# A hybrid SSD and attention encoder layer on 8 cores: two gate units and the SSD scale moved into the key stage, one wait put a stage later, the first pair's loads spread, and two load blocks swapped

## The chip, the cores and the metric

The kernel runs on the 8 cores of one Trainium2 chip, one program on all cores and one launch. A core has TensorE for matrix products (PE, and PEld for its weight loads), VectorE (DVE), ScalarE (ACT), GpSimd (POOL), SyncE (SP, which here only issues transfers), and 16 DMA engines. The cores do not talk to each other. The metric is the device time in microseconds of the slowest core.

## The reference

One layer for two sequences of 1024 and 2048 positions, all in f32. Cut to what matters:

```python
h = rms_norm(x, norm_in)
q, k, v, z_attn, z_ssd, xbc, dt_f, dt_b = split(h @ w_in)
xs, b, c = split(silu(depthwise_conv(xbc) + bias))
y = ssd_scan(xs, dt_f, b, c) + flip(ssd_scan(flip(xs), flip(dt_b), flip(b), flip(c))) + d_skip * xs
y_ssd = rms_norm(y * silu(z_ssd), norm_ssd)
o = mixture of three dilated window attentions of rotary(q), rotary(k), v   # (128,1) (512,4) (2048,16)
y_attn = o * silu(z_attn)
x = x + concat(y_ssd, y_attn) @ w_out
y = rms_norm(x, norm_f)
```

The factor of the norm of y_ssd, one number for each position, is called the SSD scale below; silu(z_attn) is the attention gate.

## The kernel before, in words

Each core owns 416 consecutive positions of one sequence and computes for them alone. It needs h for the whole sequence (2048 slots, its own first), since the keys, the values and the states of the scan come from everywhere; so it computes those projections itself. A product in f32 is three passes: h and each weight tile are split into a high and a low part, and h_hi*w_hi, h_lo*w_hi and h_hi*w_lo are added. A **unit** is one weight tile of 128 columns (one pair of heads, or 128 channels). A unit of keys runs over 5 segments of slots (four of 416 and one of 384); units of q and of the gates run over the first segment alone, 24 matmuls of 416 columns. Each of these runs is a **group**.

The program is five stages. Each is a block with a queue of instructions for every engine, and no engine goes on to the next block before all have ended theirs.

- `channel_phase`: the norm of x, h, dt, and the units of B, x, C and the SSD gate (zs), with convolution and states of the scan on VectorE and ScalarE; then eight units of the attention gate, za0 to za7, each of them 24 matmuls, a Silu on ScalarE into one of two buffers (L412) and a store to memory (L379). A string (L176) sets the order of the units. Four groups before the end SyncE loads the first weights of the next stage.
- `value_phase`: v for all slots on TensorE in 128 ticks, copied by ScalarE into one of two `staged` tiles (L1000) and stored (L882, the last of a quarter twice, L885), and between them the SSD output of each pair. At its end ScalarE makes the SSD scale from the sum of squares, by Ln (L1049) and Exp (L1051), each behind a load of its function table, and SyncE waits until the stores of v have landed (L947).
- `key_phase`: 16 units, q0, k0, q1, k1 and so on up to k7, q7; the names k0 and so on are those of the pairs. For each group ScalarE copies the product out of PSUM into one of two `plain` tiles (L1355), SyncE issues four transfers that swap the halves of the heads (L1277, SBUF to SBUF), VectorE multiplies by cosine and sine (L1369, L1371) and adds (L1377), ScalarE puts a second copy in another order (L1330, L1337), and SyncE stores. Before a new unit, ScalarE converts its weights to the high part (L162) and GpSimd makes the low part (L166); SyncE fetches weights (L153) two units ahead. PSUM holds four groups. ScalarE's queue runs, for each group: the weights of the next unit (if it is the first group of a unit), the copy of this group, the reordering of the group before. When unit k4 begins, SyncE issues the loads of the first pair's tiles for the next stage in one go: two masks, and the k and q tiles of pair 0 (`first_pair_load`, L1217 to L1225, 6 transfers, 2445 KB).
- `window_phase`: for each of the 8 pairs scores, softmax and weighted sums. SyncE's queue is `load_v(0)` (12 transfers, 2160 KB, 512-byte rows in part), `load_kq(1)` (4 transfers, 1888 KB), and then for each pair p `load_kq(p + 2)`, which waits for the scores of pair p, and `load_v(p + 1)`. TensorE begins with all scores of pair 0, and then for each pair runs transposes, into which the scores of the next pair are put: the first part of the scores of pair p + 1 comes after four transposes of pair p (L1558), and the first use of the values of pair p (`weigh_near`, L1606) a few microseconds later.
- `output_phase`: the last product, the residual and the norm. The SSD scale is used here.

## Time and profile before

| | |
|---|---|
| runs shown, us | 1314.73, 1297.41 (the median), 1223.35 |
| the profiled execution, us | 1227.54 |
| its span, slowest core (5) | 1225.7 us |
| spans of the 8 cores | 1205.9 to 1225.7 us |
| PE busy | 1121.7 us, 92% |
| DVE, ACT, POOL busy | 634.2, 484.1, 223.4 us |
| moved by DMA | 149.36 MB, 122 GB/s in the mean |

How to read it: the span is from the first to the last instruction of a core; the device time has some microseconds around it (1227.54 against 1225.7). Shares of busy time are averages over five stages with different limits. A row of the timeline has the start in us from the span's start, the length, the engine and the line, and in brackets how long the engine had been idle before it and what released it. PE's rows overlap a little, since matmuls are pipelined.

### The profile page before, as it was taken

To read this page: it belongs to the slowest core of one execution; us is meant where nothing else is said; L and a number is where in the kernel's file an instruction comes from. 1 tells how busy PE (TensorE), PEld (TensorE's weight loads), DVE (VectorE), ACT (ScalarE), POOL (GpSimd) and SP (SyncE) were. 2 spreads that over 40 slices of the span, in tenths; PEclk is the share of its full clock that TensorE was granted. 3 is DMA by queue.
4 is the path that set the end of the run, shared out by engine and by line. 5 is a ranking of instruction groups with operands and counts; after the bars stand their busy time and mean duration, and the time that the engine had idled before them with its cause. 6 is when DMAs were issued, how large, how long until landed. Compare 5 with 4: busy or idle time off the path is not lost. (4 is left out here: it accounts for less than half of the span.)

```text
span 1225.7 us, 20822 instructions; the slowest of 8 cores (1205.9 to 1225.7 us)
## 1 busy us (share of the span) xinstructions
PE 1121.7 (92%) x8454; PEld 1016.9 (83%) x8454; DVE 634.2 (52%) x1100; ACT 484.1 (39%) x979; POOL 223.4 (18%) x128
## 2 busy tenths in 40 slices
PE   3789999999999889999999899998995799996997
PEld 2679999999999879898989799998994577775775
DVE  4564855556466614455654035544443455665733
ACT  6564342323223233343433233333334356562312
POOL 1003221011012441323131111211100000003630
PEclk9898999999999899999999899998997889997999
DMA  6332211110012356353535245555535795823611
GB/s 178 107 97 73 92 63 33 39 36 29 32 36 68 109 166 181 92 164 98 160 88 164 93 126 162 180 177 200 166 104 161 236 273 159 243 89 111 199 35 56
DMA packets 99846, 149.36 MB, mean 122 GB/s; under 512 B 13055, under 2 KB 79791, under 8 KB 97575
## 3 DMA queue, kind: packets, MB, share of 16 engines
q1 hardware_dynamic: 99751, 148.03, 40.0%
q8 instruction: 67, 1.10, 0.4%
q14 instruction: 28, 0.23, 0.1%
HBM read 100.79 MB, written 37.11 MB: 113 GB/s over the span
## 5 line engine op out<-in xcount | busy, mean ns | idle before, releaser
L1145 PE MATMUL value_out<-value_hi,h_hi 128*128 128x256 f32 x512 | 150.2, 293 | 3.5 <-ACT value_hi L994 3.5
L1145 PE MATMUL value_out<-value_lo,h_hi 128*128 128x256 f32 x512 | 144.0, 281 | 0.3 <-POOL value_lo L953 0.3
L1145 PE MATMUL value_out<-value_hi,h_lo 128*128 128x256 f32 x512 | 143.7, 281 | 0.0
L166 POOL TENSOR_TENSOR chan_w_lo<-chan_w_raw,chan_w_hi 128x1024 fp32r<-128x1024 f32 x28 | 79.9, 2856 | 341.6 <-ACT chan_w_hi L162 341.6
L112 PE MATMUL chan_out<-h_hi,chan_w_hi 128*128 128x416 f32 (+2 forms) x544 | 119.0, 361 | 1.3 <-ACT chan_w_hi L162 1.3
L112 PE MATMUL chan_out<-h_hi,chan_w_lo 128*128 128x416 f32 (+2 forms) x544 | 114.1, 352 | 0.1
L112 PE MATMUL chan_out<-h_lo,chan_w_hi 128*128 128x416 f32 (+2 forms) x544 | 114.0, 352 | 0.0
L1145 PEld LDWEIGHTS value_out<-value_hi,h_hi 128*128 128x128 f32 x512 | 96.6, 189 | 10.4 <-issue 6.1
L112 PEld LDWEIGHTS chan_out<-h_lo,chan_w_hi 128*128 128x128 f32 x544 | 102.0, 190 | 0.6
L112 PEld LDWEIGHTS chan_out<-h_hi,chan_w_hi 128*128 128x128 f32 x544 | 99.9, 192 | 3.1 <-issue 1.8
L112 PEld LDWEIGHTS chan_out<-h_hi,chan_w_lo 128*128 128x128 f32 x544 | 101.1, 188 | 1.6 <-POOL chan_w_lo L166 0.5
L1145 PEld LDWEIGHTS value_out<-value_hi,h_lo 128*128 128x128 f32 x512 | 96.7, 189 | 2.6 <-issue 2.6
L1145 PEld LDWEIGHTS value_out<-value_lo,h_hi 128*128 128x128 f32 x512 | 96.7, 189 | 0.5 <-POOL value_lo L953 0.5
L1371 DVE TENSOR_TENSOR key_by_sin<-key_swapped,key_table 128x416 f32<-128x416 f32 (+1 forms) x48 | 40.4, 841 | 104.9 <-DMA key_swapped<-key_plain 104.8
L112 PE MATMUL key_out<-h_hi,key_w_hi 128*128 128x416 f32 (+1 forms) x384 | 82.7, 359 | 11.3 <-ACT key_w_hi L162 11.3
L1844 POOL TENSOR_TENSOR out_w_lo<-out_raw,out_w_hi 128x1024 fp32r<-128x1024 f32 x16 | 41.1, 2592 | 242.1 <-ACT out_w_hi L1854 242.1
L112 PEld LDWEIGHTS key_out<-h_hi,key_w_hi 128*128 128x128 f32 x384 | 73.4, 194 | 12.6 <-ACT key_w_hi L162 6.2
L112 PE MATMUL key_out<-h_lo,key_w_hi 128*128 128x416 f32 (+1 forms) x384 | 80.4, 352 | 0.0
L112 PE MATMUL key_out<-h_hi,key_w_lo 128*128 128x416 f32 (+1 forms) x384 | 79.5, 349 | 0.0
L627 DVE TENSOR_TENSOR chan_xw<-chan_tr,chan_weight 104x512 f32<-104x512 f32 (+1 forms) x32 | 22.0, 689 | 99.3 <-PE chan_tr L720 91.9
L112 PEld LDWEIGHTS key_out<-h_lo,key_w_hi 128*128 128x128 f32 x384 | 72.5, 191 | 0.8
L112 PEld LDWEIGHTS key_out<-h_hi,key_w_lo 128*128 128x128 f32 x384 | 71.3, 188 | 0.6
(257 smaller groups left out, 2075.5 us busy)
## 6 DMA issues: line engine op xcount, KB each, us to landing
chan_w_raw<-w_tiles SPq DMA_DIRECT2D x28, 512.0 KB, 3.9
s_v<-value_staged SPq DMA_DIRECT2D x36, 256.0 KB, 3.0
s_k_by<-key_k SPq DMA_DIRECT2D x8, 1152.0 KB, 5.3
key_swapped<-key_plain SPq DMA_DIRECT2D x160, 52.0 KB, 2.0
all_carry<-w_tiles SPq DMA_DIRECT2D x16, 512.0 KB, 6.5
win_v<-s_v SPq DMA_DIRECT2D x8, 1024.0 KB
out_raw<-w_out SPq DMA_DIRECT2D x16, 512.0 KB, 3.5
value_rows<-s_rows SPq DMA_DIRECT2D x32, 169.0 KB
```

The lines of the kernel that those rows point to most:

```text
L112: last = nc.tensor.matmul(out, w[:, k, :], columns(h[:, k, :]), start=start and k == 0, stop=stop and k == KT - 1)
L166: self.nc.gpsimd.tensor_tensor(self.lo[n % 2][:, :, :], self.raw[n % 2][:, :, :], self.hi[n % 2][:, :, :].bitcast(F32), ALU.subtract).then ...
L627: nc.vector.tensor_tensor(xw[nth % 2][0:n, :, :].rearrange("p j (h d) -> p j h d", d=DH), tr[number % 2][0:n, :].rearrange("p (j h d) -> p ...
L1145: last = nc.tensor.matmul(bank, h[:, k, cut], w[:, k, :], start=k == 0 and w is hi and h is h_hi and i % 2 == 0, stop=k == KT - 1 and w is ...
L1371: nc.vector.tensor_tensor(by_sin[:, 0:n], swapped[m % 2][:, 0:n], table[:, 1, at:at + n], ALU.mult).then_inc(sin_done, 1)
L1844: nc.gpsimd.tensor_tensor(w_lo[n % cut_ring][:, :], raw[n % raw_ring][:, :], w_hi[n % cut_ring][:, :].bitcast(F32), ALU.subtract).then_inc ...
```

## The change

Five edits.

1. Two units of the attention gate, za6 and za7, leave the end of the channel stage and become the last two units of the key stage, behind q7. There they use the key stage's weight ring, PSUM banks and `plain` tiles; their Silu and stores go with them.
2. At the end of the value stage ScalarE only copies the sum of squares out of PSUM into `scale`; Ln and Exp, in place on that tile, run in the key stage after the reordering that follows the copy of group 4 (the fourth segment of k0).
3. The wait for the landing of the value stores goes from the end of the value stage to the end of the key stage. The two `staged` tiles and the two semaphores are therefore allocated outside the value stage.
4. The loads of the first pair's tiles go out one behind the swap of each group, from the first group of k4 on, and the load of `k_by` is cut in four, so that there are 9.
5. In the window stage `load_kq(1)` is issued ahead of `load_v(0)`.

The core of the diff:

```diff
-    order = "dt0 B0 zs0 zs1 zs2 zs3 zs4 zs5 x0 zs6 x1 x2 x3 B1 x4 x5 x6 x7 C0 C1 zs7 za0 za1 za2 za3 za4 za5 za6 za7"
+    order = "dt0 B0 zs0 zs1 zs2 zs3 zs4 zs5 x0 zs6 x1 x2 x3 B1 x4 x5 x6 x7 C0 C1 zs7 za0 za1 za2 za3 za4 za5"
...
-                sp.wait_ge(zs_stored[i], 16 * PAIRS)
+                sp.wait_ge(zs_stored[i], 16 * (PAIRS - 1))
...
+V_QUARTERS, V_TOGETHER = 4, 4
+V_TILES = SLOTS // P
+V_SETS = V_QUARTERS * V_TILES // V_TOGETHER
+def value_stores(n):
+    return sum(2 if m // 2 % (V_TILES // V_TOGETHER) == V_TILES // V_TOGETHER - 1 and m % 2 else 1 for m in range(n % 2, n, 2))
...
-        staged = [mem.sbuf(f"staged{i}", [P, 2, width]) for i in range(2)]
...
-        stored = mem.ring("stored", 2)
...
-            for i in range(2):
-                sp.wait_ge(stored[i], 16 * halves_stored(2 * sets + i))
...
-            nc.scalar.activation(from_left[:, :], sq_ps[:, 0:OWN], ACT.Ln, scale=1.0 / D, bias=c["eps"][:, :]).then_inc(logged, 1)
-            act.wait_ge(logged, 1)
-            nc.scalar.activation(scale[:, :], from_left[:, :], ACT.Exp, scale=-0.5).then_inc(rooted, 1)
-            act.wait_ge(rooted, 1)
+            nc.scalar.copy(scale[:, :], sq_ps[:, 0:OWN])
...
-def first_pair_load(sp, t_in, scratch, first, first_in):
-    rows = slice(0, P)
-    sp.dma_start(first["mask_a"][:, :, :].rearrange("p b k -> p (b k)"), t_in["mask_a"]).then_inc(first_in, 16)
-    sp.dma_start(first["mask_b"][:, :], t_in["mask_b"]).then_inc(first_in, 16)
-    sp.dma_start(first["k_near"][:, :], scratch["k_near"][rows, :]).then_inc(first_in, 16)
-    sp.dma_start(first["k_by"][:, :, :].rearrange("p r k -> p (r k)"), scratch["k_by"][rows, :]).then_inc(first_in, 16)
-    sp.dma_start(first["q_near"][:, :], scratch["q_near"][rows, :]).then_inc(first_in, 16)
-    sp.dma_start(first["q_by"][:, :], scratch["q_by"][rows, :]).then_inc(first_in, 16)
-def key_phase(nc, t_in, h_hi, h_lo, scratch, first, first_in, carry, key_in):
+FIRST_LOADS = 9
+def first_pair_load(sp, t_in, scratch, first, first_in, n):
+    rows, k_by = slice(0, P), scratch["k_by"].rearrange("p (r k) -> p r k", k=KB_W)
+    fours = [(first["k_by"][:, r:r + 4, :], k_by[0:P, r:r + 4, :]) for r in range(0, 16, 4)]
+    to, of = [(first["mask_a"][:, :, :].rearrange("p b k -> p (b k)"), t_in["mask_a"]), (first["mask_b"][:, :], t_in["mask_b"]),
+              (first["k_near"][:, :], scratch["k_near"][rows, :]), *fours,
+              (first["q_near"][:, :], scratch["q_near"][rows, :]), (first["q_by"][:, :], scratch["q_by"][rows, :])][n]
+    sp.dma_start(to, of).then_inc(first_in, 16)
+def key_phase(nc, c, t_in, h_hi, h_lo, scratch, first, first_in, carry, key_in, scale, value_stored):
...
+    units += [Unit("za", j, W_ZA + j) for j in (PAIRS - 2, PAIRS - 1)]
...
-    rotated = list(turns)
+    rotated = [number for number in turns if groups[number][0].kind != "za"]
...
+            spread_from = next(n for n in rotated if groups[n][0].kind == "k" and groups[n][0].j == PAIRS // 2)
             for number, (unit, g) in enumerate(groups):
                 if g == 0:
                     weights.fetch(sp, unit.number + 2)
-                    if unit.kind == "k" and unit.j == PAIRS // 2:
-                        sp.wait_ge(natural_stored, 16 * natural_stores(turns[unit.groups[0] - 1]))
-                        sp.wait_ge(ordered_stored, 16)
-                        sp.wait_ge(q_stored, 16)
-                        first_pair_load(sp, t_in, scratch, first, first_in)
-                swap(number)
-                if number >= 1:
+                if number == spread_from:
+                    sp.wait_ge(natural_stored, 16 * natural_stores(turns[number] - 1))
+                    sp.wait_ge(ordered_stored, 16)
+                    sp.wait_ge(q_stored, 16)
+                if number in rotated:
+                    swap(number)
+                if 0 <= number - spread_from < FIRST_LOADS:
+                    first_pair_load(sp, t_in, scratch, first, first_in, number - spread_from)
+                if number - 1 in rotated:
                     store(number - 1)
-            store(len(groups) - 1)
+                if unit.kind == "za":
+                    sp.wait_ge(taken, number + 1)
+                    sp.dma_start(scratch["za"][unit.j * P:(unit.j + 1) * P, :], plain[turns[number] % 2][:, :]).then_inc(za_stored, 16)
             sp.wait_ge(natural_stored, 16 * natural_stores(len(rotated)))
             sp.wait_ge(ordered_stored, 16 * PAIRS)
             sp.wait_ge(q_stored, 16 * PAIRS)
+            for i in range(2):
+                sp.wait_ge(value_stored[i], 16 * value_stores(2 * V_SETS + i))
+            sp.wait_ge(za_stored, 16 * 2)
...
-                nc.scalar.copy(plain[m % 2][:, 0:n], out[number % 4][:, 0:n]).then_inc(taken, 1)
-                if number >= 1:
+                if unit.kind == "za":
+                    nc.scalar.activation(plain[m % 2][:, :], out[number % 4][:, 0:OWN], ACT.Silu).then_inc(taken, 1)
+                else:
+                    nc.scalar.copy(plain[m % 2][:, 0:n], out[number % 4][:, 0:n]).then_inc(taken, 1)
+                if number - 1 in rotated:
                     order(number - 1)
-            order(len(groups) - 1)
+                if number == 4:
+                    nc.scalar.activation(scale[:, :], scale[:, :], ACT.Ln, scale=1.0 / D, bias=c["eps"][:, :]).then_inc(logged, 1)
+                    act.wait_ge(logged, 1)
+                    nc.scalar.activation(scale[:, :], scale[:, :], ACT.Exp, scale=-0.5).then_inc(rooted, 1)
...
+            load_kq(1)
             load_v(0)
-            load_kq(1)
...
-                    pe.wait_ge(kq_in[u], 16 * (KQ_LOADS * (p // 2 + 1) + (0 if u else 2)))
+                    pe.wait_ge(kq_in[u], 16 * (KQ_LOADS * (p // 2 + 1) + (0 if u else FIRST_LOADS - KQ_LOADS)))
...
-            dve.wait_ge(first_in, 16 * (KQ_LOADS + 2))
+            dve.wait_ge(first_in, 16 * FIRST_LOADS)
...
+            staged = [hidden.enter_context(nc.sbuf_tensor(f"staged{i}", [P, 2, 2 * P], F32, side="right")) for i in range(2)]
+            value_stored = mem.ring("value_stored", 2)
+            value_phase(nc, c, t_in, h_hi, h_lo, keep, scratch, scale, carry, value_in, key_in, staged, value_stored)
```

ScalarE (ACT) at the end of the value stage; `value_sq_ps` is the sum of squares, `key_w_hi` the first work of the key stage. Before:

```order
L1000 COPY value_staged<-value_out 128x512
L1000 COPY value_staged<-value_out 128x512
L1049 ACT_TABLE_LOAD
L1049 ACTIVATE all_scale<-value_sq_ps,all_eps 128x416
L1051 ACT_TABLE_LOAD
L1051 ACTIVATE all_scale<-all_scale 128x416
L819 UNCONDITIONAL_BRANCH
L1321 UNCONDITIONAL_BRANCH
L162 CAST key_w_hi<-all_carry 128x1024
```

and now, with the place in the key stage where the functions went:

```order
L1001 COPY staged<-value_out 128x512
L1001 COPY staged<-value_out 128x512
L1050 COPY all_scale<-value_sq_ps 128x416
L828 UNCONDITIONAL_BRANCH
L1331 UNCONDITIONAL_BRANCH
L162 CAST key_w_hi<-all_carry 128x1024
```

```order
L1347 COPY key_k<-key_done 128x26x16
L1372 ACT_TABLE_LOAD
L1372 ACTIVATE all_scale<-all_scale,all_eps 128x416
L1374 ACT_TABLE_LOAD
L1374 ACTIVATE all_scale<-all_scale 128x416
L1368 COPY key_plain<-key_out 128x384
L1347 COPY key_k<-key_done 128x26x16
L162 CAST key_w_hi<-all_carry 128x1024
```

The two table loads and the two functions stand no longer ahead of the stage's end, but between two groups of k0, and a weight conversion (L162, that of k1) comes soon behind them.

SyncE (SP) in the key stage where unit k4 begins (`all_carry<-w_tiles` is a fetch of weights, `key_swapped` the swap of a group). Before:

```order
L153 DMA all_carry<-w_tiles 128x1024
L1220 DMA all_first_mask_a<-mask_a 104x928
L1221 DMA all_first_mask_b<-mask_b 128x360
L1222 DMA all_first_k_near<-s_k_near 128x544
L1223 DMA all_first_k_by<-s_k_by 128x2304
L1224 DMA all_first_q_near<-s_q_near 128x416
L1225 DMA all_first_q_by<-s_q_by 128x512
L1277 DMA key_swapped<-key_plain 32x416 x4
```

and now:

```order
L153 DMA all_carry<-w_tiles 128x1024
L1279 DMA key_swapped<-key_plain 32x416 x4
L1225 DMA all_first_mask_a<-mask_a 104x928
L1287 DMA s_q_near<-key_done 128x416
L1294 DMA s_q_by<-key_q 128x512
L1279 DMA key_swapped<-key_plain 32x416 x4
L1225 DMA all_first_mask_b<-mask_b 128x360
L1291 DMA s_k_near<-key_done 128x416
L1279 DMA key_swapped<-key_plain 32x416 x4
L1225 DMA all_first_k_near<-s_k_near 128x544
```

Six transfers stood ahead of the swap of k4's first segment; now one stands behind it, and one behind each of the next eight swaps.

SyncE at the end of the key stage and the start of the window stage, as it is now:

```order
L153 DMA all_carry<-w_tiles 128x1024
L1279 DMA key_swapped<-key_plain 32x416 x4
L1291 DMA s_k_near<-key_done 128x64
L1298 DMA s_k_by<-key_k 128x2304
L1287 DMA s_q_near<-key_done 128x416
L1294 DMA s_q_by<-key_q 128x512
L1317 DMA s_za<-key_plain 128x416 x2
L1246 UNCONDITIONAL_BRANCH
L1478 UNCONDITIONAL_BRANCH
L1488 DMA win_k_near<-s_k_near 128x544
L1489 DMA win_k_by<-s_k_by 128x2304
```

The first row is the fetch of za7's weights, and it stands ahead of the swap of q7; the stores of q7 are no longer the last ones of the stage, and the window stage begins with the keys of pair 1, where it began with the values of pair 0.

## Rows read from the trace of the kernel before

**Rows 1.** Spans and mean granted clock: the slowest core and the next.

```profile
core 5: 1225.7 us, clock 0.960
...
core 2: 1219.6 us, clock 0.967
```

**Rows 2.** Timeline, value to key: start, length, engine, line, [idle before <- releaser].

```profile
695.81 1.28 ACT L1049 ACT_TABLE_LOAD   x1
...
699.02 0.55 ACT L1051 ACTIVATE all_scale<-all_scale 128x416 f32<-128x416 f32 x1
700.03 1.99 ACT L162 CAST key_w_hi<-all_carry 128x1024 fp32r<-128x1024 f32 x2 [0.46 <-PEq L819]
...
696.22 0.49 SPq L885 DMA_DIRECT2D s_v<-value_staged  x1
...
701.13 3.14 PE L112 MATMUL key_out<-h_hi,key_w_hi 128*128 128x416 f32 x8 [5.96 <-ACT key_w_hi L162]
```

**Rows 3.** Timeline, key stage: ACT behind group 4, PE at k1's start.

```profile
726.85 0.94 ACT L1337 COPY key_k<-key_done 128x416 f32<-128x416 f32 x1 [0.51 <-DVE key_done L1377]
...
732.12 1.05 ACT L162 CAST key_w_hi<-all_carry 128x1024 fp32r<-128x1024 f32 x1
...
734.39 1.70 PE L112 MATMUL key_out<-h_hi,key_w_hi 128*128 128x416 f32 x8
```

**Rows 4.** Timeline, key stage: first and last of the six loads, and what followed.

```profile
821.15 0.34 SPq L1220 DMA_DIRECT2D all_first_mask_a<-mask_a  x1
...
824.08 0.48 SPq L1225 DMA_DIRECT2D all_first_q_by<-s_q_by  x1
...
835.16 0.59 DVE L1371 TENSOR_TENSOR key_by_sin<-key_swapped,key_table 128x416 f32<-128x416 f32 x1 [10.20 <-DMA key_swapped<-key_plain]
...
840.66 1.68 PE L112 MATMUL key_out<-h_hi,key_w_lo 128*128 128x416 f32 x8
847.69 3.11 PE L112 MATMUL key_out<-h_hi,key_w_hi 128*128 128x416 f32 x8 [5.35 <-ACT key_w_hi L162]
850.60 2.15 PE L112 MATMUL key_out<-h_lo,key_w_hi 128*128 128x416 f32 x8
```

**Rows 5.** Timeline, end of the key stage and start of the window stage.

```profile
922.00 2.36 SPq L1277 DMA_DIRECT2D key_swapped<-key_plain  x4
...
924.29 1.68 PE L112 MATMUL key_out<-h_hi,key_w_lo 128*128 128x416 f32 x8
...
932.51 0.32 SPq L1292 DMA_DIRECT2D s_q_by<-key_q  x1
...
936.08 3.43 PE L1528 MATMUL win_sc<-all_first_k_near,all_first_q_near 64*104 64x232 f32 x16 [10.11 <-PEq L1245]
```

**Rows 6.** Timeline, end of the channel stage and SP's first issue behind it.

```profile
447.53 1.67 PE L112 MATMUL chan_out<-h_lo,chan_w_hi 128*128 128x416 f32 x8
...
449.04 1.69 PE L112 MATMUL chan_out<-h_hi,chan_w_lo 128*128 128x416 f32 x8
...
453.81 0.32 SPq L916 DMA_DIRECT2D value_b_own<-s_bc  x1
```

**Rows 7.** Timeline, key stage: a fetch of weights, and the conversion that waits for it.

```profile
759.98 0.51 SPq L153 DMA_DIRECT2D all_carry<-w_tiles  x1
...
767.05 1.05 ACT L162 CAST key_w_hi<-all_carry 128x1024 fp32r<-128x1024 f32 x1 [2.10 <-DMA all_carry<-w_tiles]
```

**Rows 8.** Timeline, window stage, pair 0: PE, and SP's first load of keys.

```profile
944.60 0.43 SPq L1472 DMA_DIRECT2D win_k_near<-s_k_near  x1
...
947.78 1.63 PE L1558 MATMUL win_tr<-all_mats,win_p_a 104*104 104x104 f32 x8 [2.78 <-ACT win_pt L1457]
...
957.28 1.88 PE L1528 MATMUL win_sc<-win_k_near,win_q_near 64*104 64x232 f32 x8 [7.87 <-DMA win_q_by<-s_q_by]
...
962.66 1.66 PE L1606 MATMUL win_o_ps<-win_pt,win_v 128*64 128x104 f32 x32
```

**Rows 9.** Busy time by stretch; the last three columns: clock, DMA share, GB/s.

```profile
975.10:990.10 15.00, 14.25 (x208) 11.34 (x204) 10.33 (x42) 8.51 (x28) 0.00 (x0) 1.00 0.95 281
```

More of the change, by code:

```diff
@@ L809, in _, with value_phase @@
                     turn(past, seg, nth) if what == "turn" else add_state(past, seg)
-def value_phase(nc, c, t_in, h_hi, h_lo, keep, scratch, scale, carry, value_in, key_in):
-    quarters, width, tiles, together = 4, 2 * P, SLOTS // P, 4
-    sets = quarters * tiles // together
+V_QUARTERS, V_TOGETHER = 4, 4
[3 more added lines that the diff above has]
+    return sum(2 if m // 2 % (V_TILES // V_TOGETHER) == V_TILES // V_TOGETHER - 1 and m % 2 else 1 for m in range(n % 2, n, 2))
+def value_phase(nc, c, t_in, h_hi, h_lo, keep, scratch, scale, carry, value_in, key_in, staged, stored):
+    quarters, width, tiles, together, sets = V_QUARTERS, 2 * P, V_TILES, V_TOGETHER, V_SETS
     ticks, period = sets * KT, 14
@@ L857, in value_phase @@
             "left_done", "right_done", "joined", "y_steps", "y_done", "y_stored")
[L858 removed]
+        squared, summed = mem.sems("squared", "summed")
         block = stack.enter_context(nc.Block())
@@ L864, in pair_at @@
             return p if rest == 0 and 0 <= p < PAIRS else None
-        def halves_stored(n):
-            return sum(2 if m // 2 % (tiles // together) == tiles // together - 1 and m % 2 else 1 for m in range(n % 2, n, 2))
         @block.sync
@@ L998, in take @@
                 act.wait_ge(out_ready, n + 1)
-                act.wait_ge(stored[n % 2], 16 * halves_stored(n))
+                act.wait_ge(stored[n % 2], 16 * value_stores(n))
                 nc.scalar.copy(staged[n % 2][:, :, :], out[n % 4][:, :].rearrange("p (i n) -> p i n", i=2)).then_inc(taken, 1)
@@ L1257, in key_phase @@
         natural_stored, ordered_stored, q_stored = mem.sems("natural_stored", "ordered_stored", "q_stored")
+        za_stored, logged, rooted = mem.sems("za_stored", "logged", "rooted")
         block = stack.enter_context(nc.Block())
@@ L1933, in build @@
             channel_phase(nc, c, t_in, h_hi, h_lo, keep, scratch, carry_tile[:, :], value_in)
-            value_phase(nc, c, t_in, h_hi, h_lo, keep, scratch, scale, carry, value_in, key_in)
+            staged = [hidden.enter_context(nc.sbuf_tensor(f"staged{i}", [P, 2, 2 * P], F32, side="right")) for i in range(2)]
+            value_stored = mem.ring("value_stored", 2)
+            value_phase(nc, c, t_in, h_hi, h_lo, keep, scratch, scale, carry, value_in, key_in, staged, value_stored)
             first = {name: mem.sbuf(f"first_{name}", shape) for name, shape in
@@ L1938, in build @@
             first_in = mem.sem("first_in")
-            key_phase(nc, t_in, h_hi, h_lo, scratch, first, first_in, carry, key_in)
+            key_phase(nc, c, t_in, h_hi, h_lo, scratch, first, first_in, carry, key_in, scale, value_stored)
         mix_attn, mix_ssd = (mem.sbuf(n, [P, PAIRS, OWN]) for n in ("mix_attn", "mix_ssd"))
```

1 line of the change is left out of this document (removed).

## The prediction, made blind

> **What bounds the kernel now.** I read the busy shares first: PE is busy for 92% of the span, so in most of it only fewer PE cycles would help, and this change removes none. So I looked for the stretches in which PE stands still: PE's waits, longest first, then the timeline around each wait that lies near a line of the diff. Four of them are touched. (1) Between the value and the key stage PE idles 5.96 us; the reader is to see in [rows 2] that ScalarE works on the SSD scale until 699.57, and that the key stage begins 0.46 us behind that. (2) In [rows 4] six loads go out within 3.4 us, a swap behind them makes VectorE wait 10.20 us, and PE then waits 5.35 us for a weight conversion that stands behind that swap's result in ScalarE's queue. (3) At the end of the key stage PE idles 10.11 us [rows 5], while the last segment is rotated, reordered and stored. (4) In pair 0 of the window stage PE waits 7.87 us for the keys of pair 1 [rows 8], whose first load was issued at 944.60, 8.6 us into the stage. Each is a wait that PE makes up for nowhere later, and so each is worth its length to the end, less what takes its place.
>
> The sum is made against the profiled execution, 1227.54 us (span 1225.7, core 5). It lies 70 us below the median shown, 1297.41, and 4 above the lowest run, 1223.35; what I forecast is an execution like the profiled one.
>
> **Value to key.** Before, ScalarE's end is at 699.02 + 0.55 = 699.57 [rows 2]. Now it has, from 695.81 on, where the first table load stood, one copy of 128x416 (0.6 at most, by the Exp of that size, 0.55) and is ready at 696.4. SyncE no longer waits for the stores; its last issue ends at 696.22 + 0.49 = 696.71, and is the later of the two. With the same 0.46 of handover the key stage begins at 697.2 in place of 700.03: **2.9 us**. Bounds: 2.4, if the handover takes as much again; 3.2, if SyncE's last issue doesn't hold it (696.4 + 0.46). PE starts at half clock either way: its first eight matmuls take 3.14 us in [rows 2], against 1.69 at full clock [rows 6], and I count no gain there. The stores that are still under way are waited for over 200 us later, at no cost; they now stand in the queues ahead of the rotation table's load, whose user, VectorE, has PSUM's four groups as slack.
>
> **Ln and Exp in the key stage.** The block that moves took 699.57 - 695.81 = 3.8 us. In [rows 3] ScalarE's reordering before that place ends at 726.85 + 0.94 = 727.79, so it would end at 731.5; then come the copy of the last segment (0.5), the reordering (0.9) and k1's conversion (1.05), which ends near 734.0. PE needs it at 734.39. So 0.4 us is left of the 1.2 us that there are now (732.12 + 1.05 = 733.17): **no cost**, bounds 0 and 1.
>
> Here a rule speaks against the change. In the trace the load costs 1.28 us, and the function starts right behind it [rows 2]. The Trainium skill, ScalarE: Activation LUTs, section What ACT_TABLE_LOAD costs, counts about 2.66 us for each switch with its drain, and asks to batch calls by table set, while this change makes four switches (Ln, Exp, a Silu, and the window's Exp) of two. By that figure the sum would be about 2 us worse. The trace shows no such drain.
>
> **The gate units.** They are 24 matmuls each, three blocks of eight that start 1.51 us apart (447.53, 449.04 [rows 6]): 4.53 us. The channel stage loses 9.06 us, because PE runs there without a gap and the stage ends 453.81 - 450.73 = 3.1 us behind PE's last matmul, whichever unit is last; VectorE's last work for that stage (the states) ends before the unit that is now the last. The key stage gains the same 9.06. What changes is its tail. Before, PE ends at 924.29 + 1.68 = 925.97, and the next stage's PE begins 10.1 us later. Now q7's rotation, reordering and stores run beside za6 and za7, and behind za7 stand a Silu, a store and its landing, as at the end of the channel stage: 3.1 us. That is 7.0 us. Against it stands the fetch of za7's weights, which SyncE issues behind the swap of k7's last segment, at 922.00 + 2.36 = 924.4 [rows 5]. The slowest such fetch took 767.05 - 759.98 = 7.1 us [rows 7]; I take 6.0 as usual, since the other conversions hardly waited. The conversion (1.05) is then ready at 931.4; PE needs it at 925.97 + 4.53 = 930.5 and waits 0.9. Sum **6.1 us**, bounds 5.0 (a fetch of 7.1) and 7.0 (no wait). The Exp table of the window stage is loaded while ScalarE waits for PE's first scores, 3.43 us of PE [rows 5].
>
> **First pair's loads.** The wait and its clock cost 847.69 - (840.66 + 1.51) = 5.5 us of start, then 3.11 - 1.69 and 2.15 - 1.69, 1.9 us, at half clock [rows 4]: 7.4. Now each load (up to 377 KB) stands behind the swap of its own group and is 4.5 us ahead of the next. A fetch of weights, 512 KB, stands right ahead of a swap in every unit without PE waiting for it. SyncE's work for a group grows from some 3 us (2.36 for four swap transfers [rows 5], one store) to 3.5 of 4.53. So I take all of it, **7.4 us**; bounds 4 (some loads still push the chain) and 7.4.
>
> **Keys of pair 1 first.** PE has ended its transposes at 947.78 + 1.63 = 949.41 [rows 8], 13.4 us into the stage. Keys issued first, 1888 KB, are there by 8 or 9 us. So PE goes on at 949.41 in place of 957.28, 7.87 us. But the first use of the values comes 962.66 - 957.28 = 5.4 us behind that, now 18.8 us into the stage. When do the values land, issued second? In [rows 9] keys and then values of a later pair go out from 975.1 on, 4048 KB or 4.15 MB; 15.0 us at 281 GB/s move 4.2 MB. So 15 to 17 us, 2 us to spare. I take **7.4 us**, with half a microsecond for the next pair's keys that share the queues. Bounds: 7.9, and 0, if the values come 26.6 us into the stage, as late as they are used now. What is late next in the pair is then the chain of transposes and copies, as in every later pair.
>
> **Sum:** 2.9 + 0 + 6.1 + 7.4 + 7.4 = 23.8; 1227.5 - 23.8 = **1203.7 us**, 1.9% less. Its own range is 1200 to 1208.
>
> **The rivals.** *Better (1198):* [rows 1] show core 5 6.1 us above the next core. The time is that of the slowest core, and if the excess of core 5 is of that one execution, up to 6 us more go. Against it: some core is always the slowest.
>
> *The values become the late ones (1208 to 1211):* the later transfers run among the earlier ones, and the values land after 18.8 us. Were they as late as both blocks together are now (21.2 us, when PE's wait for the keys ends [rows 8]), 2.5 us of the gain go; at 26.6 us all 7.4. For it: the transfers of this start took 21.2 us, where [rows 9] has 15.
>
> *The spread loads still hold up swaps (1207 to 1211):* the conversion of a k unit's weights has only 1.2 us to spare [rows 3], so a swap that lands over 1.2 us late just ahead of it makes PE wait. With half of the present loss the gain falls by 3.7, with all of it by 7.4.
>
> *The table loads are dear (1206):* if each of the two switches in the key stage cost twice the row's 1.28 us, the block would end 2.6 us later, k1's conversion 2.2 us behind PE's need [rows 3], and PE would wait: 1203.7 + 2.2. This is the direction of the rule of the Trainium skill, ScalarE: Activation LUTs, told above. Against it, the function follows its load without a gap [rows 2].
>
> *Slower (1239):* each of the nine loads delays its swap so far that PE waits 2 us, and each wait brings the 1.9 us at half clock that [rows 4] show: 9 x 3.9 = 35 us in place of the 7.4, and with the other 16.4 us gained the time is 1227.5 + 35 - 7.4 - 16.4 = 1239. It decides from 24 us of lost PE time on, 2.7 us a load. Against it stands the 10.20 us wait of VectorE for six loads at once, which cost PE one wait, not one a group.
>
> *The change doesn't do what it says:* the stage could be held by something behind the scale, as the landing of the stores. But the same edit moves that wait away too, so nothing is left there that I can name. No chance of its own.
>
> **Chances.** All four gains 0.52; better 0.18; late values 0.13; held swaps 0.11; table loads 0.03; slower 0.03. The predicted time is 1203.7. Faster by over 2% means below 1203.0, about what a measurement of this kernel can tell from no change: all of "better" and somewhat under half of the first case, 0.43. Within 2%: 0.55. Slower by over 2% needs 1252, beyond any mechanism that I can price: 0.02. The range takes in better, the first case and most of the two late ones: 1196 to 1211.
>
> **What would show it.** Right: key stage's first PE work 2.9 us sooner after the last value matmul; no PE wait in k4 to k6; PE in za7 at most 1 us after za6, and 3.1 us from za7 to the window stage; scores of pair 1 right behind the transposes, and no wait at the first use of values. Wrong: a new PE wait in front of L1606 or its equal, one in front of k1, or waits one unit behind the spread loads.

## The result, and the profile after

The changed kernel took 1219.97 us (median of 20 executions, 1205.39 to 1307.98) beside 1235.82 for the kernel before (20 executions on the same chip). The ratio is 0.9857, 95% interval 0.9815 to 0.9898; a second series gave 0.9868 (0.9825 to 0.9911). So it is 1.3 to 1.4% faster, 16 to 17.5 us where 23.8 were forecast, and the median lies 9 us above the range. The median counts twelve executions in which two or more cores ran at a lower clock (0.83 to 0.955; the other eight took 1205.39 to 1211.08 us), the ratios leave out nine of the twelve, and since the first profile was such a one (cores 4 to 7 at 0.943 to 0.955), the rows below are of a second profile of the same kernel, of 1211.38 us. From its cores, for [rows 1], the slowest two and the fastest:

```profile
core 1: 1209.4 us, clock 0.969
core 2: 1193.6 us, clock 0.973
...
core 6: 1209.6 us, clock 0.965
```

Where the time went is seen stage by stage. A stage is taken from its first to its last PE instruction on each core's timeline; the table has the means of eight cores (before: of two profiles, of 1227.54 and 1226.07 us).

| stretch, us | before | changed | difference | forecast |
|---|---|---|---|---|
| start to the end of the channel stage | 444.2 | 433.6 | -10.6 | -9.1 |
| value stage | 240.5 | 242.6 | +2.0 | 0 |
| gap from value to key stage | 6.3 | 3.4 | -3.0 | -2.9 |
| key stage | 225.6 | 232.9 | +7.3 | +2.6 |
| gap from key to window stage | 10.2 | 3.4 | -6.8 | -7.0 |
| window stage, to the output's first matmul | 186.2 | 183.7 | -2.5 | -7.4 |
| output | 90.6 | 90.6 | 0 | 0 |

Both gaps came as forecast, and the channel stage is 1.5 us shorter than that. Some 4.7 us are missing in the key stage, 4.9 in the window stage and 2.0 in the value stage. One profile is one execution, and this one is the longest of its kind: in the seven profiles on record with this key stage it takes 230.4 to 232.9 us, in the six with this window stage 181.3 to 183.7. So 2.2 to 4.7 and 2.5 to 4.9 us are missing there. All rows now come from core 1, to be read against [rows 2, 3, 5]; first, the timeline from the value to the key stage and at k1's start, ScalarE and PE:

```profile
681.79 0.51 ACT L1050 COPY all_scale<-value_sq_ps 128x416 f32<-128x416 f32 x1
683.29 1.99 ACT L162 CAST key_w_hi<-all_carry 128x1024 fp32r<-128x1024 f32 x2 [0.99 <-PEq L828]
...
684.39 3.14 PE L112 MATMUL key_out<-h_hi,key_w_hi 128*128 128x416 f32 x8 [3.12 <-ACT key_w_hi L162]
...
710.06 1.56 PE L112 MATMUL key_out<-h_hi,key_w_hi 128*128 128x384 f32 x8
...
713.44 1.28 ACT L1372 ACT_TABLE_LOAD   x1
714.74 0.65 ACT L1372 ACTIVATE all_scale<-all_scale,all_eps 128x416 f32<-128x416 f32 x1
715.40 1.28 ACT L1374 ACT_TABLE_LOAD   x1
716.69 0.55 ACT L1374 ACTIVATE all_scale<-all_scale 128x416 f32<-128x416 f32 x1
717.15 0.46 ACT L1368 COPY key_plain<-key_out 128x384 f32<-128x384 f32 x1
...
718.24 1.06 ACT L162 CAST key_w_hi<-all_carry 128x1024 fp32r<-128x1024 f32 x1
```

PE's wait is 3.12 us in place of 5.96. The block in the key stage takes 3.8 us, the price that the prediction moved over, and the function follows its load at once. It starts 3.38 us behind PE's first matmul of k0's last segment (710.06). On this core PE waits 0.47 us for k1; seven of the eight cores wait at all, two of them 1.03 and 1.14 us, 0.45 in the mean.

The key stage's loss lies in units k5 and k6, whose first matmuls wait for their weights' conversion on every core (1.16 and 1.96 us in the mean, 0.55 to 2.34). Core 1, by engine: ScalarE, VectorE and SyncE ahead of k5, then PE at k5 and k6:

```profile
826.81 0.91 ACT L1347 COPY key_k<-key_done 128x416 f32<-128x416 f32 x1 [0.82 <-DVE key_done L1393]
827.54 1.04 ACT L162 CAST key_w_hi<-all_carry 128x1024 fp32r<-128x1024 f32 x1
...
821.98 0.59 DVE L1387 TENSOR_TENSOR key_by_sin<-key_swapped,key_table 128x416 f32<-128x416 f32 x1 [1.69 <-DMA key_swapped<-key_plain]
824.11 0.59 DVE L1393 TENSOR_TENSOR key_done<-key_by_cos,key_by_sin 128x416 f32<-128x416 f32 x1 [1.54 <-DMA s_k_near<-key_done]
...
820.63 0.57 SPq L1225 DMA_DIRECT2D all_first_k_near<-s_k_near  x1
821.24 0.43 SPq L1291 DMA_DIRECT2D s_k_near<-key_done  x1
821.77 2.37 SPq L1279 DMA_DIRECT2D key_swapped<-key_plain  x4
...
828.72 1.76 PE L112 MATMUL key_out<-h_hi,key_w_hi 128*128 128x416 f32 x8 [1.26 <-ACT key_w_hi L162]
...
857.81 3.08 PE L112 MATMUL key_out<-h_hi,key_w_hi 128*128 128x416 f32 x8 [1.91 <-ACT key_w_hi L162]
860.68 1.95 PE L112 MATMUL key_out<-h_lo,key_w_hi 128*128 128x416 f32 x8
```

The reader is to see a store (821.24) issued right behind a load (820.63): VectorE waits 1.54 us for its landing before it may overwrite its tile, and 1.69 for the swap before it. ScalarE's reordering stands behind VectorE's result, and the conversion behind the reordering, which starts 1.2 us too late for PE. At 857.81 half clock follows (3.08 and 1.95 us in place of 1.69 twice). Both waits and their half clock, 3.1 and some 1.6 us, add up to the missing 4.7.

The window stage on core 1's timeline, SyncE and then PE, to be read against [rows 5, 8]:

```profile
922.24 0.33 SPq L1488 DMA_DIRECT2D win_k_near<-s_k_near  x1
...
933.52 2.72 SPq L1515 DMA_DIRECT2D win_za<-s_za  x1
936.35 1.44 SPq L1488 DMA_DIRECT2D all_first_k_near<-s_k_near  x1
...
971.36 0.43 SPq L1523 DMA_DIRECT2D all_mix_ssd<-s_mix  x1
...
914.47 1.76 PE L112 MATMUL key_out<-h_hi,key_w_hi 128*128 128x416 f32 x8 [0.98 <-ACT key_w_hi L162]
...
922.27 3.05 PE L1544 MATMUL win_sc<-all_first_k_near,all_first_q_near 64*104 64x232 f32 x16 [3.01 <-PEq L1246]
...
935.13 1.88 PE L1544 MATMUL win_sc<-win_k_near,win_q_near 64*104 64x232 f32 x8
...
943.07 2.98 PE L1622 MATMUL win_o_ps<-win_pt,win_v 128*64 128x104 f32 x32 [1.96 <-DMA win_za<-s_za]
...
979.36 1.41 PE L1648 MATMUL win_o_ps<-win_pt,win_v 128*64 128x26 f32 x41
982.08 0.88 PE L1648 MATMUL win_o_ps<-win_pt,win_v 128*64 128x26 f32 x23 [1.32 <-issue]
```

And its busy time by stretch, as in [rows 9] (last three columns: clock, DMA share, GB/s):

```profile
922.27:925.27 3.00, 3.00 (x16) 2.29 (x16) 1.37 (x8) 1.90 (x4) 0.00 (x0) 0.57 0.10 16
925.27:943.07 17.80, 12.96 (x129) 8.13 (x128) 9.84 (x43) 11.56 (x42) 0.00 (x0) 0.78 0.98 272
```

The scores of pair 1 start right behind the transposes, without a wait for keys. But the values end 20.8 us into the stage (19.8 in the mean of the cores, before 25.7; forecast 18.8). By then 272 x 17.8 = 4842 kB and 48 more have moved, 4.9 MB; keys and values are 4.15. So nearly 0.75 MB of transfers issued from 936.35 on went in between, and the first 3 us moved next to nothing. The wait has a price behind it: the granted clock is 0.50 of full speed from 945 to 950 us,

```profile
945.00:950.00 5.00, 5.00 (x33) 4.46 (x30) 2.20 (x11) 0.72 (x2) 0.00 (x0) 0.50 0.97 273
```

and from the first use of the values in pair 0 to that in pair 1 it takes 24.06 us here, 24.06 and 21.58 on the two other cores that wait over 1.9 us for values, and 20.04 on the other five (1.2 us more in the mean than before). Then comes a second loss: in pair 1 PE stands still 1.32 us after 41 of 64 matmuls of one line, waiting for nothing that the profile shows ("issue"). Seven of eight cores have this gap with over 0.5 us (0.72 to 1.94); in the two profiles of before three and two of eight have it (0.85 to 1.37), among them core 5:

```profile
994.92 1.41 PE L1632 MATMUL win_o_ps<-win_pt,win_v 128*64 128x26 f32 x41
997.33 0.88 PE L1632 MATMUL win_o_ps<-win_pt,win_v 128*64 128x26 f32 x23 [1.00 <-issue]
```

Pair 1 takes 22.9 us in the mean of the cores in place of 21.3.

### The profile page after: what moved, and what is told of

It reads as the page before. It is cut to its first block and busy times, and to the rows that moved or that the text cites. A ratio compares the mean times of both kernels' runs of the same rounds, so it can differ in the third digit from the quotient of the medians.

```text
span 1224.2 us, 20830 instructions; the slowest of 8 cores (1196.0 to 1224.2 us)
## 1 busy us (share of the span) xinstructions
PE 1144.6 (94%) x8454; PEld 1035.6 (85%) x8454; DVE 628.6 (51%) x1100; ACT 485.7 (40%) x982; POOL 222.3 (18%) x128
## 5 line engine op out<-in xcount | busy, mean ns | idle before, releaser
L1143 PE MATMUL value_out<-value_hi,h_hi 128*128 128x256 f32 x512 | 156.8, 306 | 3.4 <-ACT value_hi L995 3.4
L1143 PE MATMUL value_out<-value_lo,h_hi 128*128 128x256 f32 x512 | 150.2, 293 | 0.3 <-POOL value_lo L954 0.3
L1143 PE MATMUL value_out<-value_hi,h_lo 128*128 128x256 f32 x512 | 150.1, 293 | 0.0
L166 POOL TENSOR_TENSOR chan_w_lo<-chan_w_raw,chan_w_hi 128x1024 fp32r<-128x1024 f32 x26 | 74.7, 2873 | 330.4 <-ACT chan_w_hi L162 330.4
L1143 PEld LDWEIGHTS value_out<-value_hi,h_hi 128*128 128x128 f32 x512 | 104.7, 204 | 11.1 <-issue 7.3
L1143 PEld LDWEIGHTS value_out<-value_hi,h_lo 128*128 128x128 f32 x512 | 104.8, 205 | 3.0 <-issue 3.0
L1143 PEld LDWEIGHTS value_out<-value_lo,h_hi 128*128 128x128 f32 x512 | 104.9, 205 | 0.5 <-POOL value_lo L954 0.5
L112 PE MATMUL key_out<-h_lo,key_w_hi 128*128 128x416 f32 (+1 forms) x400 | 84.9, 355 | 0.0
L166 POOL TENSOR_TENSOR key_w_lo<-all_carry,key_w_hi 128x1024 fp32r<-128x1024 f32 x18 | 43.9, 2439 | 187.0 <-ACT key_w_hi L162 187.0
L112 PEld LDWEIGHTS key_out<-h_lo,key_w_hi 128*128 128x128 f32 x400 | 76.3, 193 | 0.9
```

Of the source, the lines that this page charges most:

```text
L112: last = nc.tensor.matmul(out, w[:, k, :], columns(h[:, k, :]), start=start and k == 0, stop=stop and k == KT - 1)
L166: self.nc.gpsimd.tensor_tensor(self.lo[n % 2][:, :, :], self.raw[n % 2][:, :, :], self.hi[n % 2][:, :, :].bitcast(F32), ALU.subtract).then ...
L1143: last = nc.tensor.matmul(bank, h[:, k, cut], w[:, k, :], start=k == 0 and w is hi and h is h_hi and i % 2 == 0, stop=k == KT - 1 and w is ...
```

## The experiments

Differences in us below are of the ratios to the kernel before, times 1226. The interval of the changed kernel's own ratio, 0.9868, is 5.3 us to either side, so by time alone no single edit to it is told apart from it; only the kernel with all repairs is. What the single edits show is read from waits and stages, as means of eight cores. Edits are against the changed kernel, unless said otherwise.

**The changed kernel itself**, for comparison with the next three.

> The changed kernel unaltered, run beside the other three of this group, so that their differences are read against it on the same chip. Expected: a ratio to the kernel before of 0.986 (1.4% less), the same two PE waits for a conversion in units k5 and k6 (about 0.8 and 1.8 us), a wait of 0 to 3 us for the values of pair 0, and on some cores a gap of 1 to 3 us in PE's instruction stream in pair 1.

0.9868 (0.9825 to 0.9911); its rows are those above.

**Values first again** (last edit undone).

```diff
-            load_kq(1)
             load_v(0)
+            load_kq(1)
```

> The changed kernel with the last edit alone undone: values of pair 0 are issued in front of the keys of pair 1 again. Theory (the values became the late ones, and the transfers behind them share the queues): keys first is worth only some 2.5 us, so this is 2 to 4 us slower than the changed kernel. Rival (the 7.4 us of the prediction are gained, and something else in the window stage costs 5 us whatever the order): 7 us slower. In the trace PE should wait 4 to 8 us for q_by of pair 1, and the first use of the values should come 24 to 26 us into the stage in place of 20.

0.9886 (0.9866 to 0.9907): 2.2 us slower, not told apart from zero by the intervals, but the window stage says it: 188.1 us in place of 181.3 to 183.7, and on core 1

```profile
940.84 1.88 PE L1544 MATMUL win_sc<-win_k_near,win_q_near 64*104 64x232 f32 x8 [10.39 <-DMA win_q_by<-s_q_by]
```

The edit is worth 4.4 to 6.8 us in its stage as it stands, not 7.4. The key stage's waits at k5 and k6 are there here too, but sum to 2.2 us in the mean in place of 3.1, which shows how much they move from one execution to the next.

**The loads in a burst again.**

```diff
-                if 0 <= number - spread_from < FIRST_LOADS:
-                    first_pair_load(sp, t_in, scratch, first, first_in, number - spread_from)
 ... (at number == spread_from, ahead of its swap)
+                    for n in range(FIRST_LOADS):
+                        first_pair_load(sp, t_in, scratch, first, first_in, n)
```

> The changed kernel with all nine loads of the first pair again in one burst at the start of unit k4, ahead of the swap. Theory (the spread loads brought back only part of the burst's loss, since two conversions still come late by 0.8 and 1.8 us): one PE wait of 5 to 6 us with 2 us at half clock behind it, in place of 2.6 us of waits, so 4 to 5 us slower than the changed kernel. Rival (the spread gains all of the 7.4 us, the waits in k5 and k6 are of another origin and stay): 7 us slower, and the waits of 0.8 and 1.8 us are still there.

0.9911 (0.9883 to 0.9939): 5.3 us slower, not told apart. One wait of 6.2 to 9.6 us (mean 7.55) at k5, none at k6; on core 3:

```profile
833.34 3.12 PE L112 MATMUL key_out<-h_hi,key_w_hi 128*128 128x416 f32 x8 [7.78 <-ACT key_w_hi L162]
```

The key stage is 4.8 us longer (237.75 against 232.9, and 7.3 against the lowest, 230.4). So the spread gains 5 to 7 us over a burst of the same nine and leaves a loss of its own: the waits at k5 and k6 belong to the loads. The burst of nine costs more than the burst of six did, 7.55 us of waiting against 6.3 in the two profiles of before.

**The SSD half's load four pairs later.**

```diff
-                if p == 1:
+                if p == 5:
                     sp.dma_start(mix_ssd[:, :, :], ...).then_inc(ssd_in, 16)
```

> The changed kernel with the load of the 1664 KB of the SSD half moved from behind the loads of pair 2 and the values of pair 2 to four pairs later. Theory (the gap in PE's instruction stream in pair 1, 1.4 and 3.2 us on two cores of die 0, comes while all DMA queues are full): with less to move there the gap goes and the time falls by 1 to 3 us. Rival (keys and values alone fill the queues at that moment): the gaps stay and the time is the same within 1 us.

0.9830 (0.9807 to 0.9852): 4.7 us faster, more than expected, but not told apart; the window stage takes 181.0 us. The gap is gone from pair 1 on all eight cores and stands in pair 5 on four, at the same line. Core 6, SyncE and PE:

```profile
1040.88 0.45 SPq L1523 DMA_DIRECT2D all_mix_ssd<-s_mix  x1
...
1051.69 0.53 PE L1648 MATMUL win_o_ps<-win_pt,win_v 128*64 128x26 f32 x11 [3.06 <-issue]
```

It begins 7.75 us behind that load's issue (1051.69 - 3.06 - 1040.88), on core 1 above 9.4 us. The gap follows this load, not the pair.

**The nine loads in calmer places.**

```diff
-            spread_from = next(n for n in rotated if groups[n][0].kind == "k" and groups[n][0].j == PAIRS // 2)
+            spread_from = next(n for n in rotated if groups[n][0].kind == "k" and groups[n][0].j == 2)
+            calm = [n for n in rotated if n >= spread_from and groups[n][0].kind == "k" and groups[n][1] in (0, 1)]
...
-                if 0 <= number - spread_from < FIRST_LOADS:
-                    first_pair_load(sp, t_in, scratch, first, first_in, number - spread_from)
+                if number in calm[:FIRST_LOADS]:
+                    first_pair_load(sp, t_in, scratch, first, first_in, calm.index(number))
```

> The changed kernel with its nine single loads at other places: one behind the swap of the first and of the second segment of k2, k3, k4, k5 and of the first of k6, so that three or more segments without a load follow before the next weight conversion. Theory (the waits left in k5 and k6, 1.2 and 2.0 us on the mean of the eight cores, come because loads stand in the three segments ahead of a conversion whose slack is 1.2 us): both waits go, PE waits nowhere over 0.5 us between 800 and 870, the key stage is 3 to 4 us shorter, the time 2 to 4 us less. Rival (any load costs its swap the same wherever it stands): waits of 0.5 to 2 us at each of k3 to k7, and the time the same or longer.

0.9847 (0.9821 to 0.9873): 2.6 us faster, not told apart, and the key stage takes 229.2 us, 1.2 to 3.8 less than in the seven profiles of the changed key stage. No core waits for k5; five of eight still wait for k6, by 0.7 to 1.3 us. PE's waits from 690 us to the last unit, core 1 of the changed kernel (k1, k5 and k6) and then core 2 of this one (k1 alone), in total, times, longest:

```profile
PE key_out L112 <- ACT key_w_hi L162: 3.6, 3, 1.9
```

```profile
PE key_out L112 <- ACT key_w_hi L162: 0.9, 1, 0.9
```

Place decides, not number: three segments without a load are enough for the chain to catch up, nearly.

**Later loads held until the values have landed.**

```diff
             for p in range(PAIRS):
+                if p == 0:
+                    sp.wait_ge(v_in[0], 16 * (V_LOADS + 1))
                 load_kq(p + 2)
```

> The changed kernel in which the loads of pair 2's keys and pair 1's values, at the start of the window stage, are issued only when the values of pair 0 have landed. Theory (the values of pair 0 are late because later transfers share the queues with them): the first use of the values comes 17 to 18.5 us into the stage on every core, without the waits of up to 4 us, and the time falls by 1 to 2 us. Rival (the queues move 4.05 MB no sooner, or the loads held back are late next): the waits stay, or one of 2 us and more for keys or values comes one pair later, and the time is the same or longer.

0.9860 (0.9836 to 0.9883): 1.0 us faster, not told apart; the window stage takes 179.3 us, 2.0 to 4.4 less. The first use of the values comes 17.0 to 18.8 us into the stage (mean 17.9, against 19.2 to 20.0 in the eight other profiles with keys first and no hold), with no wait over 1.4; two cores wait 1.07 and 0.88 us for the next pair's values. So the values were late because of what was issued behind them, and 18.8 was a fair forecast without it. The gap in pair 1 stayed on three cores (1.59 to 2.22 us).

**The SSD half in eight loads.**

```diff
-                if p == 1:
-                    sp.dma_start(mix_ssd[:, :, :], scratch["mix"].rearrange("(k p) n -> p k n", p=P)).then_inc(ssd_in, 16)
-            sp.wait_ge(ssd_in, 16)
+                sp.dma_start(mix_ssd[:, p, :], scratch["mix"][p * P:(p + 1) * P, :]).then_inc(ssd_in, 16)
+            sp.wait_ge(ssd_in, 16 * PAIRS)
```

> The changed kernel with the 1664 KB load of the SSD half cut into eight of 208 KB, one behind each pair's loads. The load four pairs later took 4.6 us off the time, and the gap in PE's instruction stream moved with it from pair 1 to pair 5 on four of eight cores (0.5 to 3.1 us). Theory (the gap needs the long backlog that this one load adds to a pair's 4048 KB): with 208 KB a pair the gap is gone in all pairs, and the time is 3 to 6 us less than the changed kernel's. Rival (the gap needs only some load at that moment): gaps come in several pairs and the time is the same or longer.

0.9856 (0.9828 to 0.9883): 1.5 us faster, not told apart, and below the 3 to 6 expected. But the gap is gone from its place in pair 1 on all cores; the only one over 0.3 us is of 0.48 us in pair 4 of core 3, at another line. From the first values to the last it takes 140.9 us in the mean against 143.8. The late values stay, as nothing here touches them: six cores wait 1.2 to 4.6 us.

**The wait for the value stores put back.**

```diff
+            for i in range(2):
+                sp.wait_ge(stored[i], 16 * value_stores(2 * V_SETS + i))
             sp.wait_ge(y_stored, 16 * PAIRS)
```

> The changed kernel with the wait for the landing of the value stores put back at the end of the value stage, while the Ln and Exp stay in the key stage. Theory (both things held the stage: ScalarE until 3.4 us behind SyncE's last issue, and the last store's landing, about 3.2 us behind its issue): the gap in PE's work from value to key stage is 5.5 to 6.3 us again in place of 3.4, and 2 to 3 us are lost. Rival (Ln and Exp alone held it): the gap stays at 3.4 to 4 us and the time is the same.

0.9912 (0.9886 to 0.9939), 5.4 us slower, not told apart; the gap itself is 5.9 us in the mean in place of 3.4, which accounts for 2.5, and the mean span is 0.7 us longer. So edit 2 alone gains 0.5 of the 3.0 us. Edit 3 alone was not run; that ScalarE would then hold the stage, until 2.9 us behind SyncE's last issue [rows 2], is argued.

**All repairs together**, with Ln and Exp at `number == 2` in place of 4.

> The changed kernel with four things put right together: first pair's loads behind the first two segments of a k unit, pair 2's keys and pair 1's values held until the values of pair 0 have landed, the SSD half in eight loads, Ln and Exp two groups earlier (behind the second segment of k0). Theory (each cures a wait of its own, and each wait lay on the path): key stage 3 to 4 us shorter than the changed kernel's 232.9, no wait in front of k1, window stage up to the output's first matmul near 177.5 in place of 183.7 with no gap in PE's stream; the time 8 to 10 us less than the changed kernel's, a ratio to the kernel before of 0.979 to 0.981. Rival (the slowest core of eight is set by shared transfers, which only move to another place): 4 us less at most, 0.984.

0.9758 (0.9744 to 0.9772): 13.5 us faster than the changed kernel, 29.7 faster than the kernel before; more than the theory and the rival expected. Key stage 229.0, window stage 178.1 (before 186.2), and 139.8 us from the first to the last values on every core. The spans, for the rows at the top (slowest and fastest core), and PE's waits from 690 to 1090 us on the slowest:

```profile
core 3: 1196.4 us, clock 0.977
core 4: 1185.2 us, clock 0.980
```

```profile
PE win_sc L1546 <- PEq L1246: 3.0, 1, 3.0
PE key_out L112 <- ACT key_w_hi L162: 2.7, 4, 1.2
PE win_o_ps L1624 <- DMA win_za<-s_za: 1.6, 1, 1.6
```

One repair did not work: five cores still wait for k1, four by 0.2 to 0.5 us and one by 1.6. The sum, 13.5, is more than the three parts (2.6, 1.0 and 1.5), but each of these carries the 5.3 us of the kernel that it is measured against. On the mean of the cores the span is 10.6 us shorter than in the table's profile, 3.9 of them in the key stage and 5.6 in the window stage. The rest is the slowest core's: here the cores lie within 11.2 us of each other, against 16.0 above.

**The gate units back in the channel stage**, first in the changed kernel, then in the repaired one (`za6 za7` in the channel order again, no `za` units in the key stage), and the kernel before once more.

> The changed kernel with the first edit alone undone: the last two gate units are again in the channel stage. Expected for the time: 6 to 7 us slower, with a gap of 10 us between the key and the window stage in place of 3.4 and no wait in front of the last unit. For the value stage, which grew from 240.5 us to 242.6 on the mean of the cores without an edit in its PE work: if the units' move is the cause, it is back at 240.5; if the landing of the loads at its start merely differs from execution to execution, or comes of another edit, it stays at 242 to 242.6.

> The kernel before, unaltered, for a second profile of it. If the value stage's 240.5 us belong to that kernel, they are there again, with 0.4 to 2.6 us of waiting for the first loads; if it was the one execution, in which core 3 began that stage 6 us ahead of the next and 13 us ahead of the last, it is 242 us here, and the waits 1 to 3.5 us. The stretch from the start of the window stage to the output, 185.4 us on the mean before, is expected at 184 to 188.

> The kernel with the four repairs, but with the last two gate units in the channel stage again, as in the kernel before: what the units' move is worth where the other waits are cured and the times scatter less (interval of 0.0014 on either side). Against the repaired kernel's ratio of 0.9758: the forecast's own term, 6.1 us, would give 0.981; the stages' balance (gap of 10.4 in place of 3.4 us, no wait of 0.85 us in front of the last unit, 1.3 us less in the value stage) gives 4.9 us, 0.980; if something else of the move is dear, as the changed kernel's direct comparison (1.7 us, not told apart from zero) may hint, 0.976 to 0.977. The value stage is expected at 241.0 to 241.5 us in place of 242.0.

In the changed kernel 0.9882 (0.9864 to 0.9900), 1.7 us slower and not told apart from zero; in the repaired one 0.9846 (0.9814 to 0.9878), 10.8 us slower. On the mean of the cores the units back cost 4.7 us in the repaired one (span 1196.7 against 1192.0), with a key to window gap of 10.2 us against 3.4; in the changed one that profile is 1.6 us shorter (1201.0 against 1202.6), as the table's has the longest key and window stages of its kernel. So the term is borne out by its gap, and in direction in the repaired kernel; its worth to the end I leave at 2 to 11 us. The value stage is 241.3 and 240.6 us with the units back, 240.5 in the second profile of before, and 242.0 to 243.1 in the nine profiles of the runs above, which have the units moved. So the units' move does lengthen it, by 1.3 to 2 us. The wait for its first loads in PE's waits, core 1 of the changed kernel and core 0 with the units back:

```profile
PE value_e_ps L1160 <- DMA value_c_own<-s_bc: 3.6, 1, 3.6
```

```profile
PE value_e_ps L1160 <- DMA value_c_own<-s_bc: 1.4, 1, 1.4
```

The mean of the eight cores is 2.8 against 1.3 us. Why a load that is issued in the same place, 3.4 us behind PE's last matmul of the channel stage, lands 1.8 us later (6.2 us behind its issue against 4.4) stays open; nothing was tried on it.

The first of these runs shows one thing more. Ln and Exp stand behind group 4 as in the changed kernel, and no core waits for k1. Core 0, PE at k0's last segment and ScalarE:

```profile
712.71 1.56 PE L112 MATMUL key_out<-h_hi,key_w_hi 128*128 128x384 f32 x8
...
714.92 1.28 ACT L1371 ACT_TABLE_LOAD   x1
```

The block starts 2.21 us behind that segment's first matmul (2.17 to 2.73 on the eight cores), where the changed kernel has 2.7 to 4.1. So the wait for k1 needs the units' move too, and it is not the block alone. What the move does to these first groups stays open.

## Why the prediction was right and wrong

**Value to key, 2.9 us:** right to a tenth (6.3 to 3.4), and so was the reason that two things held the stage.

**Ln and Exp, no cost (0 to 1):** the block's 3.8 us are right, and with the units back the 0.4 us left are enough on every core. The step that failed is to count the block's start from the old trace, 2.15 us behind the last segment's first matmul: with the units moved it starts 2.7 to 4.1 us behind, and PE waits 0.45 us in the mean and 1.14 on the worst core. The Trainium skill, ScalarE: Activation LUTs, What ACT_TABLE_LOAD costs, gives about 2.66 us for a switch, 1283 ns of them for the load itself. The load agrees with the 1.28 us here; the rest is not seen, as the function starts 0.01 to 0.02 us behind the load.

**Gate units, 6.1 us:** the gap fell by 6.8 (7.0 forecast), the fetch of the last unit's weights costs 0.90 in the mean (0.9 forecast). The step that failed is "What changes is its tail": the value stage, which stands in no term of the sum and so was put at nothing without a reason, is 1.3 to 2.0 us longer.

**Spread loads, 7.4 us:** the failing step is "So I take all of it". The argument was that a fetch of 512 KB stands ahead of a swap in every unit at no cost. But that is one transfer in a unit of six groups, followed by groups that catch up; nine in a row, each ahead of a store that VectorE waits for, add up to more than the 1.2 us of slack ahead of a conversion. Of the 7.4 us the table's profile has 2.7 (7.4 less the missing 4.7), the seven with this key stage 2.7 to 5.2. It was the rival "the spread loads still hold up swaps".

**Keys first, 7.4 us:** keys behaved as forecast, values did not. The step that failed is "15 to 17 us, 2 us to spare": 4.15 MB at 281 GB/s takes for granted that the queues start at once and carry nothing else. (By the rows the transposes end 13.3 us into the stage and the values are due at 18.7, where it has 13.4 and 18.8; nothing hangs on that.) They gave 272 GB/s, but some 3 us later, and with 0.75 MB of the next pair's loads among them. That is the rival "the values become the late ones": the first values are used 5.9 us sooner in the mean, not 7.4. Part of this 1.5 is that the term was read from core 5, which waited 7.87 us for the keys, where the two profiles of before have 6.5 in the mean. Another 2.8 us lie between the first and the last values (141.0 us before, 143.8 now): 1.2 in pair 0, at the lower clock behind the wait for values, and 1.6 in pair 1, where the gap in PE's stream is. The waits for values themselves are 1.6 us in the mean here, so with the 1.2 behind them the late values cost 2.8. The last 0.7 lie behind the values, and I have not traced them. The trace of before had this gap on three cores, on core 5 one of 1.00 us ending at 997.33, 7 us behind [rows 9], and I had put it into no case.

**The range:** both rivals came true at once. I priced them as alternatives, from 1207 to 1211 each. Together, with the value stage and the gap, they take some 10 of the 23.8 us on the mean of the cores (4.7 + 4.9 + 2.0, less the 1.5 by which the channel stage ended sooner), so that the mean span fell by 13.5. The profiled 1211.38, its slowest core's time, lies 7.7 above the forecast, just outside the range, and the median of 1219.97 lies 9 above the range.

## What to carry to other kernels

Put large transfers in the places where the chain that waits on the queue has the longest stretch before its next deadline; spreading them evenly puts some of them right ahead of one. What is issued behind a transfer delayed it too, here by 1.9 us (19.8 against 17.9): hold the later loads back until the urgent one has landed, and cut a load that nobody awaits. Rivals of different stages add; price their sum, and compare stages on the mean of the cores, since the slowest core alone hid or magnified single terms here (the units' 4.7 us of the mean showed as 10.8).

## What the hardware showed that was not expected

PE stood still for 0.3 to 4.9 us in the middle of one line's matmuls with no semaphore to wait for, while the queues carried a backlog; on core 1 of the changed kernel the granted clock is 0.71 in the 4.9 us behind the gap. It followed a load of 1664 KB from pair 1 to pair 5 and vanished from there when the load was cut in eight. The trace lists packets of kind "instruction", of 16384 bytes on queue 8, on the same DMA engines. The longest gap is on core 3 of the burst run; the packet line is that of the window from 984.7 to 985.7 us, and from 976 to 984.7 there is no packet of that queue:

```profile
980.88 1.41 PE L1648 MATMUL win_o_ps<-win_pt,win_v 128*64 128x26 f32 x41
987.22 1.48 PE L1648 MATMUL win_o_ps<-win_pt,win_v 128*64 128x26 f32 x23 [4.94 <-issue]
...
q8 instruction: 1, 0.02, 5.7%
```

This packet runs from 984.76 to 985.67, inside the gap, and PE goes on 1.55 us behind its end. The same holds for all 56 gaps over 0.3 us that the twelve profiles with such gaps have in this stage: PE goes on 1.1 to 1.6 us behind the end of such a packet, whether the gap is 0.3 or 4.9 us long, while the packets come some 8 us apart. That PE stood still because its own instructions came late is concluded from this coincidence. What in the queues held the packet up is not shown, beyond that the gap moved with the large load.
